# First dots moved to TensorE, attention units reordered by pairs, and the last norm shared with GpSimd

**Profiler page.** One profiled execution on the slowest core, in us unless ns is written; L12 is line 12 of the kernel. 1 busy time (PEld: TensorE's weight loads), 2 busy tenths in 40 slices (PEclk: granted clock), 3 DMA queues, 4 the chain that ended last, 5 costly groups with the idle time before them and its releaser, 6 DMA issues.

```text
span 1368.8 us, 21727 instructions
## 1 busy us (share of the span) xinstructions
PE 1343.9 (98%) x8028; PEld 1163.3 (85%) x8028; DVE 784.4 (57%) x1438; ACT 508.4 (37%) x792; POOL 174.8 (13%) x219
## 2 busy tenths in 40 slices
PE   5999999999999999999999999999999999999997
PEld 4889898989988888888899898987898888888887
DVE  7775666646775556663366767666666423344333
ACT  5624241414533113332236454544454321234220
POOL 7351514241100000000001202010020000000000
PEclk9999999999999999999999999999999999999999
DMA  9363434313464446552224122212223322333211
GB/s 375 135 222 118 148 115 138 124 47 96 150 219 167 184 184 243 187 185 92 92 64 153 63 95 76 93 63 64 76 62 123 96 89 92 107 104 95 92 62 62
DMA packets 47495, 169.42 MB, mean 124 GB/s; under 512 B 5168, under 2 KB 7344, under 8 KB 46912
## 3 DMA queue, kind: packets, MB, share of 16 engines
q1 hardware_dynamic: 46816, 164.21, 34.8%
q10 hardware_dynamic: 608, 4.23, 0.8%
HBM read 166.29 MB, written 2.13 MB: 123 GB/s over the span
## 4 chain that ended last, share of the span: by engine, by line
PE 95%; DVE 2%; issue 1%; ACT 1%; POOL 0%; DMA 0%; POOLq 0%; DVEq 0%; ACTq 0%
PE bank L824 23%; PE bank L826 23%; PE bank L825 23%; PE bank L921 4%; PE bank L922 4%; PE bank L923 4%; PE bank L998 2%; PE bank L1191 2%; PE bank L1207 2%; PE bank L1177 1%; PE bank L1017 1%; PE bank L987 1%; PE bank L1221 1%; PE bank L1223 1%; PE bank L1222 1%
## 5 line engine op out<-in xcount | busy, mean ns | idle before, releaser
L378 ACT ACTIVATE whi<-raw 128x1024 fp32r<-128x1024 f32 x204 | 215.3, 1055 | 267.1 <-PE bank L826 245.8
L1349 DVE TENSOR_TENSOR wlo<-raw,whi 128x1024 fp32r<-128x1024 f32 x205 | 253.3, 1248 | 12.9 <-ACT whi L378 12.9
L748 POOL TENSOR_TENSOR rst<-ssq,mhalf 128x8 f32<-128x8 f32 (+1 forms) x28 | 43.7, 1572 | 1060.6 <-DVE ssq L1294 885.5
L1648 DVE TENSOR_TENSOR scr<-scr 128x512 f32<-128x512 f32 x64 | 44.3, 692 | 119.6 <-ACT scr L575 119.6
L575 ACT ACTIVATE scr<-bank 128x512 f32<-128x512 f32 x64 | 38.2, 597 | 184.8 <-PE bank L826 184.8
L824 PE MATMUL bank<-h3hi,whi 128*128 128x512 f32 (+1 forms) x288 | 105.5, 366 | 0.0
L824 PE MATMUL bank<-h1hi,whi 128*128 128x512 f32 (+1 forms) x288 | 105.5, 366 | 0.0
L824 PE MATMUL bank<-a0hi,whi 128*128 128x512 f32 (+1 forms) x288 | 105.4, 366 | 0.0
L824 PE MATMUL bank<-a1hi,whi 128*128 128x512 f32 (+1 forms) x288 | 105.4, 366 | 0.0
L825 PE MATMUL bank<-h1lo,whi 128*128 128x512 f32 (+1 forms) x288 | 105.2, 365 | 0.0
L825 PE MATMUL bank<-h3lo,whi 128*128 128x512 f32 (+1 forms) x288 | 105.2, 365 | 0.0
(11 more groups left out here) (262 smaller groups left out, 3136.9 us busy)
## 6 DMA issues: line engine op xcount, KB each, us to landing
raw<-stream SPq DMA_DIRECT2D x208, 512.0 KB, 4.1
mring<-mod_rows SPq DMA_DIRECT2D x80, 512.0 KB, 3.6
modf<-mod_rows SPq DMA_DIRECT2D x16, 512.0 KB, 15.3
fb<-negf ACTq DMA_DIRECT2D x4, 1024.0 KB, 5.4
x<-x_t SPq DMA_DIRECT2D x4, 512.0 KB, 5.8
out_t<-x SPq DMA_DIRECT2D x8, 256.0 KB, 2.2
wf<-w_forget SPq DMA_DIRECT2D x1, 512.0 KB, 4.3
par<-params SPq DMA_DIRECT2D x1, 86.0 KB, 2.0
```

What stands on the lines that cost most here:

```text
L378: S.activation(whi[:, j, :], raw[:, j, :], ACT.Copy).then_inc(w_hi, 1)
L748: G.tensor_tensor(rst[:, at:at + n], ssq[:, at:at + n], mhalf[:, 0:n], ALU.pow).then_inc(done, 1)
L1349: V.tensor_tensor(wlo[:, j, :], raw[:, j, :], whi[:, j, :].bitcast(F32), ALU.subtract).then_inc(w_lo, 1)
L1648: V.tensor_tensor(scr[j % 2][:, :], scr[j % 2][:, :], scr[j % 2][:, :], ALU.mult).then_inc(ff_sq, 1)
```

**Old kernel.**

| | before |
|---|---|
| time, median of 3 runs | 1371.05 us (1370.51 to 1371.32) |
| the profiled execution | 1370.48 us, span 1368.8 us |
| TensorE busy | 1343.9 us, 98% of the span |
| VectorE busy | 784.4 us, 57% |
| ScalarE busy | 508.4 us, 37% |
| GpSimd busy | 174.8 us, 13% |
| granted TensorE clock, mean | 0.998 of full speed |
| 0 to 33 us: TensorE busy | 18.07 us |
| 742 to 776 us (FoX, step 0): TensorE busy | 34.00 us |
| 936 to 974 us (FoX, last step): TensorE busy | 37.73 us, VectorE 26.33 us |
| 1340 us to the end: TensorE busy | 20.77 us |

**Reference program.**

```python
c_act = jax.nn.silu(c)
for i in range(2):
    mod = c_act @ w_mod[i] + b_mod[i]
    sh1, sc1, g1, sh2, sc2, g2 = jnp.split(mod, 6, axis=-1)
    h = rmsnorm(x, norm1_w[i]) * (1 + sc1) + sh1
    x = x + g1 * (hgrn2_mixer(h) if i == 0 else fox_mixer(h))
    h = rmsnorm(x, norm2_w[i]) * (1 + sc2) + sh2
    x = x + g2 * (jnp.square(relu(h @ w1[i])) @ w2[i])
return rmsnorm(x, final_w)

# fox_mixer, 16 heads of 64, blocks of 128 queries
s = q @ k.T * 64 ** -0.5 + (F[:, None] - F[None, :])   # F = cumsum(log_sigmoid(fz + b_f))
p = softmax(where(causal, s, -inf))
o = (p @ v) * sigmoid(g)
```

**Patch.** Four places change. (1) For tile 1 of the first norm, the two dots (`ON_PE`: scale and shift) become 8 matmuls of one column each on TensorE, before the first products, with their `modf` rows laid out for it; VectorE reads the sums from PSUM, and norms tiles 0 to 2 in a row. GpSimd takes one root of 4 columns where it took two of 2. (2) In FoX TensorE does the values of the pair before, the scores of the next pair and the transposes of the first unit in one go, then dense work, the second unit's transposes, dense work; ScalarE and VectorE follow that order, with exponents and scaling two units ahead. (3) In the last step waits are finer, the copies out of the transposes come in another place on VectorE, and `FPIECES` is dealt out anew. (4) For the last norm the sums that are ready are taken during the last products, and two of the eight last tiles are scaled on ScalarE ahead and multiplied on GpSimd, from a copy of the spread root that TensorE and ScalarE make for it; the order of the last stores follows.

```diff
+ON_PE = (KT + 1, 1)
+POOL_LAST = 2
+        DOTS_AT = (ps[2][:, 8:9], ps[7][:, 0:1])
-        FPIECES = [0, 0, 0, 2, 0, 2, 1, 2, 1, 2, 1, 2, 1, 2, 1, 2]
+        FPIECES = [0, 0, 0, 2, 0, 2, 2, 1, 2, 1, 1, 2, 1, 2, 1, 2]
...
# sync: the last stores
+            for k in range(POOL_LAST, KT - 2, 2):
+                sp.wait_ge(out_t_ready, KT + k + 2 - POOL_LAST)
+                store(k, 1)
+            sp.wait_ge(out_first, POOL_LAST)
+            store(0, 1)
+            sp.wait_ge(out_t_ready, 2 * KT - POOL_LAST)
+            store(KT - 2, 1)
...
# ScalarE: last norm
                     if n == 4:
+                        for k in range(POOL_LAST):
+                            S.activation(x[:, k, part(1)], x[:, k, part(1)], ACT.Copy,
+                                         scale=par[:, C_FIN + k:C_FIN + k + 1])
                         square_half(n, 1, 6)
                         square_half(n, 1, 7)
+                        act.wait_ge(bc_again, 1)
+                        S.activation(scr[0][:, part(1)], ps[0][:, 0:TH], ACT.Copy).then_inc(last_bc, 1)
...
# ScalarE: FoX
-                for u in range(0, UNITS, 2):
-                    exponents(s, u)
-                    exponents(s, u + 1)
-                    for v in (u, u + 1):
-                        ...
+                if s == 0:
+                    exponents(0, 0)
+                    exponents(0, 1)
+                for u in range(UNITS):
+                    dense = [(-1, 7)] if s == u == 0 else ended(s, u, FENDS)
+                    for s_, b in ended(s, u, FENDS):
+                        fox_evict(s_, b)
+                    if turn_of(s, u):
+                        turned_out(*turn_of(s, u))
+                    if UNITS * s + u + 2 < UNITS * GROUPS:
+                        exponents(*divmod(UNITS * s + u + 2, UNITS))
+                    ...
# GpSimd
-            pool.wait_ge(n_var, 1)
-            for i in (0, 2):
-                ins = G.tensor_tensor(rst[:, i:i + 2], ssq[:, i:i + 2], mhalf[:, 0:2], ALU.pow)
-            ins.then_inc(n_rst, 1)
+            root(n_var, 1, TT, n_rst)
...
+            pool.wait_ge(last_bc, 1)
+            for k in range(POOL_LAST):
+                G.tensor_tensor(x[:, k, part(1)], x[:, k, part(1)], scr[0][:, part(1)], ALU.mult).then_inc(out_first, 1)
...
# TensorE: start
+            def first_dots():
+                for i, m in enumerate(ON_PE):
+                    pe.wait_ge(modf_in[m], 16)
+                    for k in range(KT):
+                        mm = PE.matmul(DOTS_AT[i], cols(modf[:, m, :], k), csil[:, k:k + 1],
+                                       start=k == 0, stop=k == KT - 1, skip_group_check=True)
+                    mm.then_inc(pe_dot, 1)
...
             spread_0()
+            first_dots()
...
+                    if k == 0 and j == 3:
+                        pe.wait_ge(h_t, 2)
# TensorE: FoX
-                for u in range(UNITS):
-                    if u % 2 and u + 1 < UNITS:
-                        scores(s, (u + 1) // 2)
-                    elif u % 2 and s + 1 < GROUPS:
-                        scores(s + 1, 0)
-                    ...
-                    transposes(s, u)
-                    for i in FHALVES[s][u] if s or u else ():
-                        fox_half(s, i, between)
-                    if s == GROUPS - 1 and FPIECES[u]:
-                        ...
-                    if u % 2:
-                        values(s, u // 2)
+                for u in range(0, UNITS, 2):
+                    if u:
+                        values(s, u // 2 - 1)
+                    elif s:
+                        values(s - 1, UNITS // 2 - 1)
+                    ...
+                    if u + 2 < UNITS:
+                        scores(s, u // 2 + 1)
+                    elif s + 1 < GROUPS:
+                        scores(s + 1, 0)
+                    for v in (u, u + 1):
+                        if s or v:
+                            transposes(s, v)
+                        ...
+                        for i in FHALVES[s][v] if s or v else ():
+                            fox_half(s, i, between)
+                        if s == GROUPS - 1 and FPIECES[v]:
+                            ...
+            values(GROUPS - 1, UNITS // 2 - 1)
...
# TensorE: last norm (first_sums(4, 1) now stands between the last products)
             mlp(1, h3, a1, 3)
-            sums(4, 1)
+            last_sums(4, 1)
             spread(4, 1)
+            for i in range(2):
+                mm = PE.transpose(cols(ps[0], i), rst[:, 2 + i:3 + i].broadcast_to([P, P]), ident[:, :])
+            mm.then_inc(bc_again, 1)
# VectorE: start
-            normed_0(0).then_inc(x_n, 1)
-            link(row_dot(SC1 + 1))
-            first_gain(1, mod[:, SC1 + 1:SC1 + 2])
+            for k in range(SCALES):
+                normed_0(k).then_inc(x_n, 1)
+            dve.wait_ge(pe_dot, 1)
+            first_gain(1, DOTS_AT[0])
             lower_0(0)
-            row_dot(SH1 + 1).then_inc(h_t, 1)
-            normed_0(1).then_inc(x_n, 1)
-            normed_0(2).then_inc(x_n, 1)
+            dve.wait_ge(pe_dot, 2)
+            V.tensor_scalar(mod[:, SH1 + 1:SH1 + 2], DOTS_AT[1], par[:, C_BMOD + SH1 + 1:C_BMOD + SH1 + 2], None,
+                            ALU.add).then_inc(h_t, 1)
...
# VectorE: FoX
             lower_ahead(4 * L + 4)
+            scaled(1)
             for s in range(GROUPS):
                 for u in range(UNITS):
                     c = UNITS * s + u
-                    ahead = u % 2 and c + 1 < UNITS * GROUPS
-                    if ahead:
-                        biased(c + 1)
-                    if u % 2 == 0:
-                        scaled(c + 1)
-                    turned(s, u)
-                    if ahead:
-                        biased(c + 2)
-                        scaled(c + 1)
+                    ahead = c // 2 * 2 + 3 < UNITS * GROUPS
+                    if s < GROUPS - 1 or u % 2 == 0:
+                        turned(s, u)
+                    if u % 2 == 0 and ahead:
+                        biased(c + 2)
+                        biased(c + 3)
                     ...
+                    if s == GROUPS - 1 and u % 2 == 0:
+                        turned(s, u + 1)
+                    if ahead:
+                        scaled(c + 2)
                     ...
# VectorE: last norm, finished(th)
-                for k in range(KT):
+                for k in range(POOL_LAST * th, KT):
```

More of the change, by code:

```diff
@@ L152, in build @@
         masked = sem("masked")
-        cact, c_bc, cb_in = sem("cact"), sem("c_bc"), sem("cb_in")
+        cact, c_bc, cb_in, pe_dot = sem("cact"), sem("c_bc"), sem("cb_in"), sem("pe_dot")
         sq0, add0, sq0_used = sem("sq0"), sem("add0"), sem("sq0_used")
@@ L185, in build @@
         out_t_ready, out_done = sem("out_t_ready"), sem("out_done")
+        bc_again, last_bc, out_first = sem("bc_again"), sem("last_bc"), sem("out_first")
         TH = T // 2
         NORM0_BANKS = ps[2:4]
+        DOTS_AT = (ps[2][:, 8:9], ps[7][:, 0:1])
         OUT_UPD, MLP_UPD, LAST_UPD = 12, 8, 10
@@ L364, in _, with store @@
             alone(23, QUADS)
[L365 to L368, removed]
+            def store(k, th):
+                sp.dma_start(out_t[:, k:k + 2, part(th)], x[:, k:k + 2, part(th)]).then_inc(out_done, 16)
+            for k in range(0, KT, 2):
+                sp.wait_ge(out_t_ready, k + 2)
+                store(k, 0)
+            for k in range(POOL_LAST, KT - 2, 2):
[5 more added lines that the diff above has]
+            store(KT - 2, 1)
             sp.wait_ge(out_done, 16 * KT)
@@ L604, in fox_evict @@
                 if what == "g":
+                    if s:
+                        act.wait_ge(fy_t, 2 * s)
                     S.activation(gs[:, j, :], ps[bank + j][:, :], ACT.Copy).then_inc(fx_g, 1)
@@ L676, in _ @@
                     forget(s + 1)
-                for u in range(0, UNITS, 2):
-                    exponents(s, u)
-                    exponents(s, u + 1)
-                    for v in (u, u + 1):
[L681 to L691, removed]
+                if s == 0:
[9 more added lines that the diff above has]
+                        exponents(*divmod(UNITS * s + u + 2, UNITS))
+                    if u == UNITS - 1:
+                        gates(s)
+                    if s and u == 0:
+                        y_upper(s - 1)
+                    for s_, b in dense:
+                        fox_hi(s_, b)
             y_upper(GROUPS - 1)
@@ L868, in spread_0, with first_sums @@
                 mm.then_inc(n_bc, 1)
+            def first_dots():
[5 more added lines that the diff above has]
+                    mm.then_inc(pe_dot, 1)
             def sums(n, th):
+                first_sums(n, th)
+                last_sums(n, th)
+            def first_sums(n, th):
                 bank = ps[SUMS_BANK[n][th]]
                 pe.wait_ge(x_acc, adds_at(n, th))
-                pe.wait_ge(x_sq, squares_at(n, th))
```

(60 more changed lines are left out.)

**Estimate beforehand.** TensorE, busy for 98% of the span, was taken to set the end nearly everywhere. Savings of 2.3 us at the start, 3.2 in FoX and 0.9 at the end sum to 6.4 us, giving 1364.7 us, range 1361.0 to 1368.5.

**Effect.** About level: a run takes 0.20% less time than it did.

| | before | after |
|---|---|---|
| time, median of 12 runs | 1370.47 us (1369.40 to 1372.21) | 1368.18 us (1366.84 to 1369.00) |
| ratio, 95% interval | | 0.9980 (0.9973 to 0.9987) |
| the profiled execution's span | 1368.8 us | 1366.1 us |

What follows compares the result with a forecast made beforehand.

Steps and rivals of the forecast that it cites:

- 2.3 us at the start: First norm and first products: most of TensorE's 2.13 us wait for the third group's low part back, plus a little: 2.3 us.
- 3.2 in FoX: FoX on TensorE: one entry from dense work into values or scores per pair instead of two, 32 pairs: 3.2 us.
- 0.9 at the end: Last norm and last tiles: sums moved ahead and two of eight tiles off VectorE, 0.9 of 1.2 us counted.
- the dots on TensorE fall into time in which it waits anyway: Start, TensorE: the two dots moved there fill time in which it waits anyway; no duration was given for them.
- two dots leave VectorE and bring that engine some 2.5 us ahead: Start, VectorE: without two dots of 1.27 us each it is some 2.5 us ahead of the third group's low part.
- The single root: Start, first norm: one root lets the norm start a little sooner; no separate size given.
- unit price: FoX, TensorE: an entry from dense work into values costs about 0.1 us; the same was taken for scores.
- the zero counted for VectorE's order in the last step: FoX's last step: the 0.27 us wait for the transposes' copy may go or another may come; counted as zero.
- the sums that move ahead cost 0.4 us: End, last norm: the sums that move ahead cost 0.4 us, counted within the end's 1.2 us.
- two tiles less on VectorE: End: two of the eight last tiles, 0.4 us each, leave VectorE; GpSimd's path takes about as long as the six left.
- The way to the slower side: FoX: every pair waits 0.27 us or more on VectorE; at 0.4 us a pair, 12.8 us, giving 1377 us; slower: chance 0.04.

**Why the prediction was wrong.**

The forecast was 1364.7 us, 6.4 us less than before, from three terms: 2.3 us at the start, 3.2 in FoX, 0.9 at the end. Measured are 2.3 us in all. The time lies within the range that was stated, 0.3 us below its upper end, but two of the three terms gave nothing and the third 2.0 of its 3.2 us. The main cause of what was measured is the new order in FoX: with it alone the kernel took 1369.28 us where the kernel before took 1371.02, and FoX, between the same two instructions, takes 240.9 to 241.0 us in the four traces that have exactly the new order and 242.8 to 242.9 us in the three that have the old one. With only the start changed the kernel took 0.9995 of the time (0.9986 to 1.0004), with only the end changed 1.0003 (0.9994 to 1.0012): neither gives anything that these runs can measure.

**The start, 2.3 us: the failed step is "the dots on TensorE fall into time in which it waits anyway".** That was said without a price. Two dots are 16 products of one column, and they took 6.83 us, 0.43 us each, as much as a dense product of 512 columns takes at that place. The idle time that they were to fill, between the spread of the norm's root and the first dense product, was 4.07 us. So the first dense product moved from 22.18 to 24.0 us. The step beside it, that two dots leave VectorE and bring that engine some 2.5 us ahead, failed with it: the two dots of 1.27 us each left VectorE, but it now waited 1.32 and 2.47 us for TensorE's sums. The first dense products come in groups, one for each 128-row tile of the normed input, and the low part that the third group waits for (what the high part leaves of the tile) was ready at 32.29 us where it had been ready at 32.43. TensorE's wait of 2.13 us before that group vanished because TensorE came later, and in an execution where its dense steps sped up sooner 1.02 us of it were back. The price could have been read beforehand from products of the same form early in the trace before, 4 of them in 1.86 us:

```profile
7.34 1.86 PE L860 MATMUL bank<-meand,sqb 128*128 128x1 f32 x8 [2.19 <-DVE sqb L1392]
```

At the end of that trace two of them take 0.44 us (1360.43 to 1360.87), 0.22 each; an estimate from that row, 3.5 us for 16, would have fitted into the 4.07 us, so the row had to be taken from the start. With each dot cut to one product (7 of 8 terms left out) that low part was ready at 29.51 us and the stage behind the start stood 2.76 us earlier than with the whole dots. The single root did bring the norm forward: TensorE waited 2.27 us for it instead of 2.64. What VectorE's work costs was judged rightly; the engine it was moved to was not free.

**FoX, 3.2 us: the mechanism and its unit price were right, the last step was not.** An entry from dense work into the narrow matmuls of the attention costs 0.1 us (0.32 us from start to start instead of 0.23), and one a pair was saved: each full step became 0.80 us shorter, 0.10 us for each of its 8 pairs. The Trainium skill, "TensorEngine Tiling (Array Packing)", section "Key Properties", says that changing the tiling mode drains TensorE; the trace agrees that the change has a price, 0.1 us here, while from dense work into the transposes, which run as 128 x 128 like the dense work, it takes 0.23 us (779.87 to 780.10), no more than a dense step. That a drain takes the 0.1 us is not shown. The step that failed is the zero counted for VectorE's order in the last step. There the dense pieces are thin, and TensorE waited 0.45 us for a copy out of the transposes and 0.84 us for the copy of the first heads' values, which stood on VectorE behind two other copies and a scaling. Instead of saving 0.8 us the last step lost 0.4, from 42.92 to 43.35 us. With that one copy taken at the head of its unit the wait of 0.84 us was gone and the step took 42.45 us. What the finer waits and the new shares of the dense pieces in that step do by themselves was not measured.

**The end, 0.9 us: two steps failed.** First, "the sums that move ahead cost 0.4 us" was booked as a saving. They moved from behind the last products to between them, on an engine that had no idle time there: the last update on VectorE came 0.44 us later, and the chain from it to the variance was 0.51 us shorter, net 0.07. Second, two tiles less on VectorE do not end the kernel earlier, since the stores behind them are bound by their transfer: 1.05 MB in 3.1 us without a break, before and after. Before, VectorE's pace and the queue's were the same: a store of 0.26 MB every 0.78 us is 336 GB/s, so that relieving one of the two gives nothing. VectorE's multiplications shrank from 3.22 to 2.44 us and the time from the first of them to the end from 5.85 to 5.80. With half of the bytes in these stores left out, from the first store to the end took 1.0 us less. The Trainium skill, "DMA: Bandwidth & Descriptors", section "Specifications", gives about 358 GB/s as the limit of HBM for one core; the stores' mean of 339 GB/s lies below it, but the loads at the start of the same trace moved 408 GB/s from 17 to 35 us, so the measurement goes beyond that figure, and what holds the stores at their rate stays open.

The way to the slower side that the prediction named, a wait in every pair, did not come: in the full steps of FoX no wait showed, and each was 0.80 us shorter.

**What to carry to other kernels.**

Work moved onto the busy engine has a price even where that engine idles: set its own duration, read from a row of the same shape at the same pace of the engine, against the idle time that it is to fill, and ask when its result reaches the engine that waits for it. Ahead of an end made of stores, look whether the queue ever runs empty; while it doesn't, computing the last tiles faster buys nothing unless the first store starts sooner. And a reordering that pays where much dense work lies between the small pieces must be followed on each engine through the step where little does.

**What the runs showed of the hardware.**

One-column products with a 128 x 128 fp32 weight cost 0.43 us each at the start, as two records of 0.21, as much as a dense matmul step of 512 columns there, and 0.22 us each at the end of the trace before, where a record follows the other by 0.11.

The first dense steps take 0.43 us, the pace that went with a granted clock of 0.54 in the run with only FoX's new order (33.5 to 37 us), close to the lower level of 1.2 GHz; later steps take 0.23 us at 2.4 GHz. The granted clock in the profile's rows reads 1.00 for these first steps all the same (24 to 29 us of the changed kernel), so at the start the level has to be read from the steps. The number of steps at 0.43 us differs from one execution to the next: 7 in the profile before and 11 in the run with only FoX's new order, both with the same start; 13 in the changed kernel and 9 in the one with half of the last bytes, both with the whole dots. The Trainium skill, "TensorE: Matmul & The Clock Gate", section "What's actually happening", says that the count of slow matmuls varies from run to run of one kernel; these runs agree. The 6.83 us of one-column products right before did not make the first dense steps fast. And behind a wait of 2.1 us the clock fell again in two of the three traces with the old start (0.54 from 33.5 to 37 us with only FoX changed, 0.54 from 32.5 to 36 us with only the end changed, 1.00 from 33 to 36 us in the profile before). The first small products of HGRN2 stood at 61.08, 62.39 and 62.52 us in the profile before and in these two, and at 60.99 to 61.60 us in the four with the whole dots: the new start may be steadier, by some tenths of a microsecond that the times do not resolve.

Dense products of 256 columns run at one of two paces in a whole stretch, 0.34 or 0.36 us for three matmuls, without any change of code: between two marks of unchanged instructions the output projection of HGRN2 took 22.88 us in the profile before and in the run with half of the last bytes, and 22.4 us in the changed kernel and with only FoX changed. What chooses the pace stays open. Two such stretches make the 1.0 us by which the two spans differ outside of FoX, the start and the end.

Loads and stores kept the DMA engines equally busy, 9 tenths or more, at different rates. The loads from 17 to 35 us of the changed kernel:

```profile
DMA packets 2014, 7.35 MB, mean 408 GB/s; under 512 B 224, under 2 KB 224, under 8 KB 2012
```

That is 3.6 KB a packet. The last stores moved 1.05 MB in 1088 packets, about 1 KB each, at 339 GB/s. Direction and packet size differ together, so which of them makes the difference is not shown.
